# Causal attention scores packed into one-bank units across heads, masked units first, SBUF addresses chosen by modelled time

### What does this kernel compute?

```python
def block(args):
    q_blk, start = args
    s = jnp.einsum('bhqd,bhkd->bhqk', q_blk, kt, preferred_element_type=jnp.float32) * scale
    q_idx = start + jnp.arange(Q_BLOCK)
    s = jnp.where(k_idx[None, :] <= q_idx[:, None], s, -jnp.inf)
    p = jax.nn.softmax(s, axis=-1).astype(vt.dtype)
    return jnp.einsum('bhqk,bhkd->bhqd', p, vt)
...
h = rmsnorm(x, pre_norm_mix[l]) * (1.0 + sc1) + sh1
z = h @ w_in[l]
...
mix = jnp.concatenate([y_mla, y_ret], axis=-1) @ w_out[l]
x = x + g1 * rmsnorm(mix, post_norm_mix[l])
...
f = (jax.nn.silu(h @ w_gate[l]) * (h @ w_up[l])) @ w_down[l]
```

### Which lines change?

Every score unit is now 512 columns, one bank: a full block of keys; the first diagonal block; the second (384 columns) with the fourth (128); and the third diagonal block (256) of an even head with that of the odd head after it. The masked units of a head stand ahead of its full ones; the shared unit of two heads stands six units before the end of the even head. All units of a query block make one list, and it is cut into items of two units (of one unit in query block 0), across heads where that falls so. An exponential covers an item. A mask operation covers a unit. A head ends when its last block of keys has been accumulated. In the planner, the bound on lifetime above which a tile is placed by size varies with the seed, and of the first 8 plans that fit the one with the shortest modelled time is taken.

```diff
     def place(self):
-        for seed in range(200):
+        for seed in range(400):
             plan = self._place(seed)
             if isinstance(plan, list):
-                return plan
-        raise RuntimeError(plan)
+                yield plan
...
-            return 1 if b.last - b.first > 1000 else 2
+            return 1 if b.last - b.first > (1000, 500, 1500, 250)[seed % 4] else 2
...
-        items = []
+        units = []
         for h in range(8):
-            if s > 0:
-                items += [(h, kb, ((0, kb, 0), (512, kb + 1, 0))) for kb in range(0, 4 * s, 2)]
-                items.append((h, 4 * s, ((0, 4 * s, 0), (512, 4 * s + 1, 128))))
-            else:
-                items.append((h, 0, ((0, 0, 0),)))
-                items.append((h, 1, ((0, 1, 128),)))
-            items.append((h, 4 * s + 2, ((0, 4 * s + 2, 256), (256, 4 * s + 3, 384))))
+            full = [[(h, kb, 0, 0)] for kb in range(4 * s)]
+            if h % 2 == 0:
+                k = max(0, len(full) - 6)
+                full[k:k] = [[(h, 4 * s + 2, 0, 256), (h + 1, 4 * s + 2, 256, 256)]]
+            units += [[(h, 4 * s, 0, 0)], [(h, 4 * s + 1, 0, 128), (h, 4 * s + 3, 384, 384)]] + full
+        per = 2 if s else 1
+        items = [units[k:k + per] for k in range(0, len(units), per)]
...
-        def emit_E(x):
-            (h, k0, parts), bk, pt, cols = x
-            act(pt.v[:, 0:cols], PP[bk // 2][:, 0:cols] if s else PS[bk][:, 0:cols], AF.Exp, [PSB[bk + i] for i in range(2 if cols > 512 else 1)], [pt], scale=SCALE)
-            if k0 >= 4 * s:
-                n = len(parts)
-                v = bcast(pt.v, [[parts[-1][0], n], [1, 128]]) if n > 1 else pt.v[:, 0:128]
-                m_ = bcast(trib.v, [[0, n], [1, 128]]) if n > 1 else trib.v
-                tt("pool", v, v, m_, ALU.mult, [pt, trib], [pt])
...
+        def emit_E(x):
+            k, bk, pt = x
+            act(pt.v[:, 0:per * 512], PP[bk // 2] if s else PS[bk], AF.Exp, [PSB[bk + b] for b in range(per)], [pt], scale=SCALE)
+            for b, u in enumerate(items[k]):
+                dg = [o for h, kb, o, c0 in u if kb >= 4 * s]
+                if dg:
+                    v = bcast(pt.v[:, b * 512 + dg[0]:b * 512 + dg[0] + 1], [[dg[-1] - dg[0], len(dg)], [1, 128]])
+                    tt("pool", v, v, bcast(trib.v, [[0, len(dg)], [1, 128]]), ALU.mult, [pt, trib], [pt])
+
+        def emit_PV(x):
+            k, bk, pt = x
+            for b, u in enumerate(items[k]):
+                lst, rd, wr = [], [pt], []
+                for h, kb, o, c0 in u:
+                    if h not in heads_acc:
+                        heads_acc[h] = (4 if s else 2) + accb[0] % 2
+                        accb[0] += 1
...
+                mm(lst, rd, wr)
+                for h, kb, o, c0 in u:
+                    ended[h] = ended.get(h, 0) + 1
+                    if ended[h] == 4 * s + 4:
+                        head_end(h, heads_acc[h])
...
-        S = Sched(S0.place())
+        best = None
+        for plan in itertools.islice(S0.place(), 8):
+            S = Sched(plan)
+            S.dry = True
+            record(nc, S, dr, arena, psum)
+            S.schedule()
+            if best is None or S.model_time < best[0]:
+                best = S.model_time, plan
+        S = Sched(best[1])
```

More of the change, by code:

```diff
@@ L2 @@
 import heapq
+import itertools
 import types
@@ L169, in __init__ @@
         self.nc = None
+        self.dry = False
     def buf(self, name, cols, dt=F32, pin=False, fix=None):
@@ L182, in buf @@
             b.addr, b.over = self.plan[b.no]
-        if self.plan is None:
+        if self.plan is None or self.dry:
             v = self.arena[:, 0:size // 4]
@@ L1296, in record, with emit_S @@
+        per = 2 if s else 1
+        items = [units[k:k + per] for k in range(0, len(units), per)]
+        begun = set()
         nL, nF = len(items), len(fill)
         done = 0
-        def emit_S(it):
-            h, k0, parts = it
-            bk = (sbk[0] % 2) * (2 if s else 1)
+        def emit_S(k):
+            bk = (sbk[0] % 2) * per
             sbk[0] += 1
[L1303 to L1311, removed]
@@ L1322, in emit_PV @@
[L1322 to L1331, removed]
+            lst, rd = [], []
@@ new lines, in emit_S @@
+            for b, u in enumerate(items[k]):
+                for h, kb, o, c0 in u:
+                    t = kb // 4
+                    lst.append((PS[bk + b][:, o:o + 512 - c0], KT[t].v[0:96, h * 512 + (kb % 4) * 128:h * 512 + (kb % 4 + 1) * 128],
+                                Qcur.v[0:96, h * 512 + c0:(h + 1) * 512], True, True, {}))
+                    rd += [(KT[t], h), (KT[t], "pe"), (Qcur, (h, 0)), (Qcur, (h, 1))]
+            mm(lst, rd, [PSB[bk + b] for b in range(per)])
+            return k, bk, PT()
@@ new lines, in emit_PV @@
+        def emit_PV(x):
+            k, bk, pt = x
+            for b, u in enumerate(items[k]):
+                lst, rd, wr = [], [pt], []
[3 more added lines that the diff above has]
+                        accb[0] += 1
+                    ab = heads_acc[h]
+                    t = kb // 4
+                    vo = (kb % 4) * 528 + h * 66
+                    for j in range(c0 // 128, 4):
+                        p0 = b * 512 + o + j * 128 - c0
+                        lst.append((PS[ab][:, j * 65:(j + 1) * 65], pt.v[:, p0:p0 + 128], Vt[t].v[:, vo:vo + 65],
+                                    h not in begun, kb == 4 * s + j, dict(skip_group_check=True)))
+                        begun.add(h)
+                    rd.append(Vt[t])
+                    wr.append(PSB[ab])
+                mm(lst, rd, wr)
+                for h, kb, o, c0 in u:
+                    ended[h] = ended.get(h, 0) + 1
+                    if ended[h] == 4 * s + 4:
+                        head_end(h, heads_acc[h])
@@ L1338, in head_end @@
                ALU.mult, [PSB[ab], rd], [(ym, h)])
-        heads_acc = {}
+        heads_acc, ended = {}, {}
         ahead = []
@@ L1343, in record @@
             if i < nL:
-                x = emit_S(items[i])
-                ahead.append(x)
+                ahead.append(emit_S(i))
+                x = ahead[-1]
             if i >= LOOK:
[L1347 to L1354, removed]
+                emit_PV(ahead.pop(0))
             if i < nL:
```

### What did one profiled run look like?

How to read it: one execution, slowest core, us unless ns; L and a number is a source line. 1 busy time by engine, 2 the same in 40 slices (tenths; PEclk the granted TensorE clock), 3 DMA queues, 4 the chain that set the end, 5 groups by cost and what they waited for, 6 DMA issues and landing times.

```text
span 2074.0 us, 39088 instructions; the slowest of 8 cores (2057.9 to 2074.0 us)
## 1 busy us (share of the span) xinstructions
PE 1873.1 (90%) x13536; PEld 973.7 (47%) x13536; DVE 812.3 (39%) x1739; ACT 959.3 (46%) x1485; POOL 623.7 (30%) x919
## 2 busy tenths in 40 slices
PE   0598999768889899999989799999999999999998
PEld 0255545434455555555544344444444444444443
DVE  3356556454354233456685422222131313122121
ACT  3466656528889999998851112121121212121111
POOL 3345456440243233335573411030201112020202
PEclk9999999988999999999999999999999999999999
DMA  7924445444333252354379812030201112030101
GB/s 227 190 60 128 124 122 130 122 82 148 86 111 95 61 104 85 83 126 115 106 181 176 216 42 82 21 102 11 91 30 63 53 51 72 21 102 21 51 21 62
DMA packets 94665, 195.51 MB, mean 94 GB/s; under 512 B 10376, under 2 KB 40584, under 8 KB 94472
## 3 DMA queue, kind: packets, MB, share of 16 engines
q1 hardware_dynamic: 65560, 162.79, 25.0%
q0 software_dynamic: 28912, 30.21, 10.0%
HBM read 172.32 MB, written 48.76 MB: 107 GB/s over the span
## 4 chain that ended last, share of the span: by engine, by line
PE 74%; DMA 8%; ACT 6%; issue 4%; SPq 3%; DVE 3%; POOL 2%; POOLq 0%; DVEq 0%; ACTq 0%
PE bank L542 72%; ACT PT L518 5%; SPq L515 3%; PE bank L549 2%; DMA W<-w 2%; DMA yg_scr<-yn 2%; DMA waf<-w_ada 1%; DMA x_scr<-xt 1%; DMA ckTb<-ck_scr 1%; DMA xa<-x_scr 1%; DVE Q L534 1%; DVE mo L529 1%; ACT yn L518 0%; DMA gp<-gpost 0%; POOL yn L521 0%
## 5 line engine op out<-in xcount | busy, mean ns | idle before, releaser
L518 ACT ACTIVATE PT<-bank 128x1024 bf16<-128x1024 f32 (+3 forms) x584 | 515.3, 944 | 75.7 <-PE bank L542 68.5
L542 PE MATMUL bank<-h2T,Wg 128*128 128x512 bf16 x1408 | 336.9, 383 | 14.3 <-ACT sgt L518 11.4
L542 PE MATMUL bank<-Q,KT 96*128 96x512 bf16 (+3 forms) x1152 | 319.9, 365 | 28.8 <-ACT PT L518 16.0
L542 PE MATMUL bank<-h2T,Wu 128*128 128x512 bf16 x1408 | 333.5, 380 | 2.0 <-DVE bag L1172 2.0
L518 ACT ACTIVATE sgt<-bank 128x512 bf16<-128x512 f32 x176 | 104.9, 597 | 477.7 <-PE bank L542 441.3
L542 PE MATMUL bank<-Wd,h1T 128*128 128x512 bf16 x1408 | 307.2, 379 | 0.0
L521 DVE TENSOR_TENSOR h1T<-bank,sgt 128x512 bf16<-128x512 f32 x176 | 121.5, 691 | 425.9 <-PE bank L542 415.9
L542 PE MATMUL bank<-W,hT 128*128 128x512 bf16 (+2 forms) x1280 | 259.6, 358 | 27.8 <-DMA W<-w 9.6
L542 PEld LDWEIGHTS bank<-V,PT 128*128 128x128 bf16 x4224 | 201.3, 97 | 124.5 <-issue 15.2
L542 PE MATMUL bank<-V,PT 128*128 128x65 bf16 x4224 | 222.4, 193 | 4.5 <-POOL PT L521 3.2
L542 PEld LDWEIGHTS bank<-h2T,Wg 128*128 128x128 bf16 x1408 | 138.1, 98 | 181.6 <-issue 20.5
(11 more groups left out here) (159 smaller groups left out, 1857.6 us busy)
## 6 DMA issues: line engine op xcount, KB each, us to landing
xt<-x SPq DMA_DIRECT2D x64, 512.0 KB, 5.4
x_scr<-xt SPq DMA_DIRECT2D x32, 512.0 KB, 2.7
xa<-x_scr SPq DMA_DIRECT2D x32, 512.0 KB, 6.2
xb<-x_scr SPq DMA_DIRECT2D x32, 512.0 KB, 3.3
out<-xb SPq DMA_DIRECT2D x32, 512.0 KB, 2.6
waf<-w_ada SPq DMA_DIRECT2D x4, 2048.0 KB, 22.6
wadab<-w_ada POOLq DMA_DIRECT2D x8, 1024.0 KB, 14.1
yg_scr<-yn SPq DMA_DIRECT2D x32, 256.0 KB, 3.3
```

The source lines that it names most:

```text
L518: return OP("act", lambda g: g.activation(out=out, in_=in_, func=func, **kw), r, w)
L542: x = g.matmul(out, lhsT=l, rhs=rh, start=st, stop=sp, **kw)
```

### How fast was the old version?

| | before |
|---|---|
| median of 3 runs | 2189.97 us (2080.72 to 2330.53) |
| profiled execution | 2075.85 us |
| span of its slowest core | 2074.0 us (cores 2057.9 to 2074.0) |
| mean granted TensorE clock, cores | 0.976 to 0.981 |
| busy in the span: TensorE, ScalarE, VectorE, GpSimd | 1873.1, 959.3, 812.3, 623.7 us |
| exponentials into PT | 584, 515.3 us busy |
| first score exponential to last value matmul | 478.2 to 1099.0 us |
| masks on GpSimd | 136, 88.5 us busy |

### Faster or slower?

New time over old: 0.9923, so faster.

The changed kernel takes 2067.62 us (median of 6 runs, 2063.41 to 2281.91) against 2084.73 us for the kernel before (6 runs, 2078.25 to 2330.53). The ratio is 0.9923, with a 95% interval of 0.9894 to 0.9952: 10 to 22 us faster. The ratio leaves out runs in which a die ran at a lower clock (two such runs had put the earlier median of before at 2189.97 us), and neither profiled execution is one of them.

A forecast was written before the change was run, and what follows sets the result against it. In attention TensorE and ScalarE were both taken as close to full, neither alone setting the pace. Terms 8 + 4 - 5 + 3 = 10 us off the profiled 2075.85 us gave 2066 us, between 2036 and 2090 us.

The forecast's parts named there:

- the address term: Loads of ckTb as attention begins: another plan may start them earlier or later; counted as 3 us of gain.
- the 8 us taken for it: Attention on ScalarE: 46 of 584 exponentials fewer, each relieving about 0.175 us at any width, 8 us gained.
- 5 us for doubled masks: Start of even heads in attention: one item waits for two masks, 1.22 us against 690 ns; 5 us lost.
- The 4 us for even pieces: Attention: even pieces take out part of the 13.6 us that score matmuls waited for exponentials; 4 us gained.
- The way to the other side: TensorE sets attention's pace, ScalarE's 8 us worthless, masks cost 0.5 us at 28 even heads, addresses lose 7 us: 2097 us.

The follow-up runs named there:

- the packing alone: Kernel before given the new score units, items and masks, with addresses still from the first plan that fits: ratio to before 0.9990 (0.9961 to 1.0019).
- the four kernels with the new plan: Changed kernel 0.9923; before with only the address choice 0.9944; changed with 56 exponentials more 0.9961; changed with masked units behind full ones 0.9968.

### Why was the prediction right in its sum and wrong in its shares?

Names used here: the front is the time up to the first score exponential; attention runs from there to the last value matmul; the hand-over from there to the first matmul of the down projection. xt is a residual tile that is stored when it is done, xa a tile of rows that is loaded back for the second block of the feed-forward, and a gate is the tile into which ScalarE writes the activated gate products.

**The outcome.** Forecast were 2066 us, in 2036 to 2090, and a change within 2%; measured were 2067.62 us and a ratio of 0.9923 (0.9894 to 0.9952). The gain forecast was 10 us, the interval says 10 to 22. That the time itself was met to 2 us is luck: the 10 us were taken from the one profiled execution of 2075.85 us, some 9 us below the median of before (2084.73 us), and the gain was some 6 us larger than forecast (0.0077 of that median is 16 us). The two errors nearly cancel.

**The main cause is the choice of addresses, at the hand-over from attention to the feed-forward.** With the new choice of addresses alone the kernel gained 0.56% (0.9944, interval 0.9917 to 0.9970) and the hand-over fell from 119.5 to 101.8 us; with the packing alone it gained nothing measurable (0.9990, 0.9961 to 1.0019) and the hand-over stayed at 118.8. The mechanism was shown by hand: in the kernel before, with its old items and old plan, only two tiles were moved off the addresses of the residual tiles xt, and the hand-over fell to 106.3 us and the ratio to 0.9941 (0.9918 to 0.9964). In the old plan a load of xa and a gate waited for the stores of those tiles, 9.6 and 8.9 us from issue to landing; ScalarE stood still behind them, and TensorE for 8.91 us, and the granted clock fell to 0.74 in that 20 us stretch.

**The step that was mis-sized is the address term.** The prediction gave the new addresses 3 us and looked for them in the loads of ckTb (the latents from which keys are made) as attention begins. That place was right: the loads themselves took nearly as long (6.60 and 7.72 us on the chain before, 6.20 and 5.90 after), but TensorE's wait for them fell from 21.1 to 14.4 us by the median of eight cores; it lies between 12.4 and 14.4 us in the four kernels with the new plan and between 19.3 and 21.1 in the three with the old one, the kernel with two tiles moved among them. But the larger part, 15.1 us, lies at the hand-over, where the prediction looked for nothing: its chain of waits was read up to 1160 us, and the two stores that were waited for were issued at 1173 and 1183. The profile's page showed it: the feed-forward's gate matmuls had 14.3 us of idle time, 11.4 of it waiting for ScalarE's gate tile, while TensorE was busy 865 of the last 874 us of that kernel. Since all tiles are planned together, a plan that is drawn anew can act on every stage; the stretch to search was the whole span.

**ScalarE's fixed cost is real, but the 8 us taken for it are not found.** The prediction took 0.175 us from every exponential saved, 8 us for 46. An exponential split in two cost 173 ns more ScalarE time by its rows, and with 56 exponentials more in the changed kernel attention took 7.6 us longer, 0.136 us each, nearly all of it as TensorE's wait for exponentials (16.0 to 23.4 us). By that measure 46 would be worth 6.2 us, as an estimate. On ScalarE the saving shows: count times mean of the group fell from 551.3 to 544.5 us, while its busy time, which leaves overlaps out, hid it (515.3 and 518.0 us). On TensorE it does not: its wait for exponentials was 15.5 us before, 14.5 with the packing alone and 16.0 after.

**The smaller terms.** Taking back 5 us for doubled masks was wrong: value matmuls waited 3.2 us for masks before and 3.0 after, with 160 masks for 136. (By the kernel's lists the first masked units share an item in heads 0, 3, 4 and 7, not in the even ones; the count of 28 is the same.) The 4 us for even pieces, read from the score matmuls' wait for exponentials between 550 and 1100 us, fell there from 13.6 to 9.8 us, but over the whole span that wait went from 16.0 to 14.8 us only: the window cut attention at another point, and the term is not borne out. Attention as a whole gained 8.6 us where 8 + 4 - 5 = 7 were forecast, but not in the waits that the prediction named: TensorE's waits of over 0.15 us within attention were 36.0 us before and 36.2 after. In the first plan's addresses the same packing gained attention only 3.1 us. What made the 8.6 us stays open.

**The front** shows 7.9 us more in the profile after, about what attention gained. With the packing alone it shows 7.1 us more, although there every tile has its old address and every engine its old order up to about 426 us: a matmul in that common part started 10.4 us later. So a difference of this size is seen between executions of the same instructions; whether the changed kernel's front is really longer is not settled.

**The way to the other side** was TensorE held by the doubled masks and a load's 7 us lost to new addresses, 2097 us. It did not come for this plan. New addresses can cost that much: when of the first eight plans that fit the changed kernel the one with the longest modelled time was taken, the kernel was slower than before (1.0096, 1.0058 to 1.0134), with a hand-over of 126.1 us.

### What carries over to other kernels?

When a change touches a planner or scheduler that sees the whole program, compare the stages one by one first, and run its two halves apart: a gain may lie where none of the edited instructions run. Compare a wait over a whole stage and over all cores: over a fixed window of one core the wait for exponentials seemed to fall by 3.8 us, and over all cores it did not fall. Two tiles at one address are a dependency; where the earlier one is still being stored when the later one is wanted, the wait is as long as what is left of a store among other traffic, and in an engine's in-order queue it stops work that has nothing to do with either. Search the address plans before tuning instructions: here the best and the worst of eight plans by the kernel's own model lay some 36 us apart on the chip, and the packing alone gave nothing measurable.

### What did the runs show that was not expected?

Stores of 512 KB, which land in 2.7 us in the median of the whole span, took 9.6 and 8.9 us in the hand-over, issued after two loads of Wd of 1024 KB from GpSimd's queue (GpSimd's timeline of the kernel before):

```profile
1168.79 1.56 POOL L515 DMA_DIRECT2D Wd<-wd  x2
```

The Trainium skill's page "DMA: Bandwidth & Descriptors", section "Issuing engines are not separate DMA queues", says that transfers from different issuing engines share the same DMA engines and interleave; the trace agrees, with a store more than three times as long beside loads of another queue. In the kernel before, from 1100 to 1200 us, the five stores of xt issued well inside a load of Wd landed after 7.05 to 9.62 us, the three others after 2.92 to 4.33 us. No run here took the loads away, so their share in it is argued, not shown. Nor did the stores become faster where the hand-over did: one took 9.57 us in the changed kernel, and two took 9.95 and 8.64 us with the two tiles moved. The gain is that TensorE's work no longer stood behind them.

The wait of 8.91 us also cost TensorE its clock: the next eight matmuls took 3.57 us for 1.89.
